# Adding scatters into four result rows per token in a mixture-of-experts block

**Trace summary.** The page is one execution under the profiler, slowest core; times in us unless marked ns, Lnnn a source line. Parts: engine busy times, 40 slices in busy tenths (PEclk is TensorE's granted clock), DMA queues, the critical chain, the costliest instruction groups (busy, mean ns, idle before and its releaser), DMA issues.

```text
span 1300.8 us, 22921 instructions
## 1 busy us (share of the span) xinstructions
PE 1261.6 (97%) x6367; PEld 725.4 (56%) x6367; DVE 837.4 (64%) x1771; ACT 740.1 (57%) x968; POOL 192.0 (15%) x373
## 2 busy tenths in 40 slices
PE   6999999999999999989999999999999999999995
PEld 6777788877777788865433333333333333333342
DVE  5837777667878555897455565555455555555578
ACT  4356452334554423113577777777677777777721
POOL 1000000000010100132122212221221221222100
PEclk9999999999999999999999999999999999999998
DMA  8832446669832551454789899999999999998396
GB/s 319 253 96 89 140 154 219 210 244 184 284 101 62 180 209 58 161 228 170 314 320 383 335 413 403 391 381 370 385 363 400 390 417 377 397 402 324 112 387 252
DMA packets 111603, 353.69 MB, mean 272 GB/s; under 512 B 20518, under 2 KB 59543, under 8 KB 85826
## 3 DMA queue, kind: packets, MB, share of 16 engines
q1 hardware_dynamic: 92642, 303.05, 63.6%
q0 software_dynamic: 18912, 50.01, 10.7%
HBM read 326.08 MB, written 47.21 MB: 287 GB/s over the span
## 4 chain that ended last, share of the span: by engine, by line
PE 79%; DVE 9%; DMA 7%; SPq 2%; issue 1%; ACT 1%; POOL 0%; ACTq 0%; DVEq 0%
PE bank L1244 25%; PE bank L1269 12%; PE bank L900 9%; PE bank L902 9%; PE bank L901 9%; DMA gu<-in_we_up 4%; PE bank L1231 3%; PE bank L1007 2%; PE bank L1254 2%; PE bank L1031 1%; DMA y_all<-y_rows 1%; PE bank L1133 1%; SPq L534 1%; DMA ada_first<-in_w_ada 1%; DVE x L2415 1%
## 5 line engine op out<-in xcount | busy, mean ns | idle before, releaser
L1244 PE MATMUL bank<-gu_use,x_t 128*64 128x512 f32 x1664 | 369.9, 597 | 0.0
L1595 ACT ACTIVATE gu_use<-gu 128x1024 f32 x208 | 209.1, 1058 | 57.3 <-PE bank L1244 32.4
L1244 PEld LDWEIGHTS bank<-gu_use,x_t 128*64 128x64 f32 x1664 | 115.2, 137 | 217.6 <-issue 217.4
L1588 ACT ACTIVATE down_use<-down 128x2048 f32 x103 | 190.9, 1901 | 0.0
L1269 PE MATMUL bank<-down_use,act_t 128*64 128x512 f32 x832 | 187.4, 592 | 0.0
L900 PE MATMUL bank<-h_hi,w_lo 128*128 128x512 f32 x432 | 173.9, 402 | 1.4 <-DVE w_lo L1745 1.4
L902 PE MATMUL bank<-h_hi,w_hi 128*128 128x512 f32 x432 | 168.7, 391 | 0.0
L2273 DVE COPY gu_use<-gu 128x1024 f32 x208 | 133.1, 691 | 55.3 <-PE bank L1244 41.8
L901 PE MATMUL bank<-h_lo,w_hi 128*128 128x512 f32 x432 | 168.4, 390 | 0.0
L1745 DVE TENSOR_TENSOR w_lo<-stream,w_hi 128x1024 fp32r<-128x1024 f32 x72 | 87.9, 1221 | 96.7 <-ACT w_hi L1361 96.6
L2239 DVE TENSOR_TENSOR pick<-slot_id,places 128x512 bf16<-128x512 f32 x53 | 36.7, 692 | 145.4 <-POOL columns L808 145.4
(11 more groups left out here) (345 smaller groups left out, 1721.6 us busy)
## 6 DMA issues: line engine op xcount, KB each, us to landing
gu<-in_we_gate SPq DMA_DIRECT2D x64, 1024.0 KB
gu<-in_we_up SPq DMA_DIRECT2D x64, 1024.0 KB
down<-in_we_down SPq DMA_DIRECT2D x64, 1024.0 KB
stream<-in_w_in SPq DMA_DIRECT2D x28, 1024.0 KB, 7.4
ada_w<-in_w_ada POOLq DMA_DIRECT2D x8, 2048.0 KB, 9.7
y_rows<-zeros SPq DMA_DIRECT2D x8, 2048.0 KB, 13.8
y_all<-y_rows SPq DMA_DIRECT2D x7, 2048.0 KB, 15.4
ada_first<-in_w_ada SPq DMA_DIRECT2D x16, 512.0 KB, 11.2
```

What stands on the lines that cost most here:

```text
L1244: last = nc.tensor.matmul(bank[item.par][rows, :], x_t[:, k, rows], gu_use[h][:, :, k, :], start=(k == 0), stop=(k == KD - 1))
L1588: nc.scalar.activation(down_use[h][:, :, :], down[:, bass.ds(slot, 1), :, :].rearrange("p o k n -> p (o k) n"), ACT.Copy).then_inc(down_ta ...
L1595: return nc.scalar.activation(gu_use[h][:, 1, ks, :], gu[:, bass.ds(slot, 1), 1, ks, :].rearrange("p o k n -> p (o k) n"), ACT.Copy)
```

**Starting point.**

| What | Value |
|---|---|
| median of 2 runs | 1303.59 us (1302.7 to 1304.47) |
| profiled execution, its own time | 1302.48 us |
| its span in the trace | 1300.8 us |
| PE (TensorE) busy | 1261.6 us, 97% |
| DVE (vector engine) busy | 837.4 us, 64% |
| ACT (ScalarE) busy | 740.1 us, 57% |
| POOL (GpSimd) busy | 192.0 us, 15% |
| HBM read, written | 326.08 MB, 47.21 MB |

**Reference program.**

```python
eidx = top 8 of 64 experts per token                  # group-limited, bias-corrected
w = s[eidx] / sum(s[eidx]) * 2.5
gate = sum(one_hot(eidx) * w)                         # [token, expert]
hg = einsum('nd,edf->nef', u, we_gate)                # 1024 -> 256
hu = einsum('nd,edf->nef', u, we_up)
act = silu(hg) * hu * gate[..., None]
routed = einsum('nef,efd->nd', act, we_down)          # 256 -> 1024
shared = (silu(u @ ws_gate) * (u @ ws_up)) @ ws_down
x = layer_norm(ALPHA * x + g2 * (routed + shared), ln2_g, ln2_b)
```

**Modification.** Each token has 4 result rows in place of 8: one for each parity of the item and each half of the partitions. The rows are cleared beforehand as they were, and each scatter adds into them (`compute_op=ALU.add`). A slot without a token is sent to a spill row of its own behind the result rows; no index is out of bounds any more. GpSimd makes a small copy before each scatter. At the end four loads of 2 MB, one per tile, go into four buffers; TensorE adds 2 of the 4 rows, the vector engine the others. The column of `table` that numbered a token's experts is gone, and so is the one that held their base, so that 5 columns are left of 7.

```diff
@@ -33,7 +33,7 @@
 CONV = 4
 NE = 64
 TOPK = 8
-BY_PE = 3
+BY_PE = 2
 EARLY = 2
 NG = 8
 EG = NE // NG
@@ -54,7 +54,9 @@
 RING = 4
 ITEMS = P
 SKIP = 4096
-COLUMNS = 7
+COLUMNS = 5
+SUMS = 4
+SPILL = SUMS * T
 PART = 16
 
 ITEM_E, ITEM_L, LOAD_E, LOAD_END = 0, ITEMS, 2 * ITEMS, 2 * ITEMS + NE
@@ -137,7 +139,7 @@
 
         bank = [ctx.enter_context(nc.psum_tensor(f"bank{b}", [P, 512], F32)) for b in range(8)]
         u_rows = nc.dram_tensor("u_rows", [T, D], F32, kind="Internal").ap()
-        y_rows = nc.dram_tensor("y_rows", [T * TOPK, D], F32, kind="Internal").ap()
+        y_rows = nc.dram_tensor("y_rows", [SPILL + 2 * P, D], F32, kind="Internal").ap()
         vectors = nc.dram_tensor("vectors", [4, D], F32, kind="Internal").ap()
         by_block = nc.dram_tensor("by_block", [2, D], F32, kind="Internal").ap()
 
...
@@ -560,9 +561,13 @@
 
                     part = 2 * b + (kind == "pr")
                     sp.wait_ge(zeros_ready, 1)
-                    for clear in ((0, 1) if part == 1 else (part,)):
+                    if part <= SUMS:
+                        clear = part - 1
                         sp.dma_start(y_rows[clear * T:(clear + 1) * T, :].rearrange("(j p) d -> p j d", p=P),
                                      bcast(zeros[:, :], 1, NT)).then_inc(rows_zeroed, 16)
+                    if part == SUMS:
+                        sp.dma_start(y_rows[SPILL:SPILL + 2 * P, :].rearrange("(j p) d -> p j d", p=P),
+                                     bcast(zeros[:, :], 1, 2)).then_inc(rows_zeroed, 16)
                 if (kind, b) == ("ga", 3):
 
                     sp.wait_ge(main_done, GROUP[("pr", KD - 1)] + 1)
@@ -671,23 +676,17 @@
                 sp.wait_ge(route_ready, 1)
                 sp.wait_ge(y_scattered[par], (pairs - 1) * 16)
             sp.wait_ge(route_ready, 1)
-            for n in range(2 * NT):
-                if n == 3:
+            results = y_rows[0:SPILL, :].rearrange("(a t p) d -> t p a d", a=SUMS, p=P)
+            for t in range(NT):
+                if t < NT - 1:
+                    sp.dma_start(y_all[t][:, :, :], results[t]).then_inc(y_in[t], 16)
+                else:
 
                     sp.wait_ge(gu_half, pairs * 4)
                     sp.wait_ge(route_ready, 1)
-                if n >= 4:
-                    sp.wait_ge(rest_read, n - 3)
-                if n in (4, 6):
-                    sp.wait_ge(rows_summed, n // 2 - 1)
-                results = y_rows[n // 2 * P * TOPK:(n // 2 + 1) * P * TOPK, :].rearrange("(p k) d -> p k d", k=TOPK)
-                first = n % 2 * TOPK // 2
-                if n < 2 * NT - 1:
-                    sp.dma_start(y_all[n % 4][:, :, :], results[:, first:first + TOPK // 2, :]).then_inc(y_in[n % 4], 16)
-                else:
-                    sp.dma_start(y_all[n % 4][:, 0:2, :], results[:, first:first + 2, :]).then_inc(y_in[n % 4], 16)
-                    sp.dma_start(y_all[n % 4][:, 2:4, :], results[:, first + 2:first + 4, :]).then_inc(y_end_in, 16)
-                if n == 3:
+                    sp.dma_start(y_all[t][:, 0:2, :], results[t][:, 0:2, :]).then_inc(y_in[t], 16)
+                    sp.dma_start(y_all[t][:, 2:4, :], results[t][:, 2:4, :]).then_inc(y_end_in, 16)
+                if t == 1:
                     sp.dma_start(ln2g_row[:, :], ln2_g.partition_broadcast(P)).then_inc(ln2_in, 16)
                     sp.dma_start(ln2b_row[:, :], ln2_b.partition_broadcast(P)).then_inc(ln2_in, 16)
             for t in range(NT - 1):
...
@@ -790,13 +788,15 @@
 
             def scatter(item):
                 projected = value_of(pool, item.n + 1)
+                wait(pool, y_out, projected)
+                wait(pool, scatter_begun, value_of(pool, item.n))
+                settle()
+                nc.gpsimd.tensor_copy(tmp_f[:, :].rearrange("p (t o) -> p t o", o=1),
+                                      place[:, 0:1, bass.ds(plan.entry(ITEM_E, 0), 1)]).then_inc(scatter_begun, 1)
                 pool.wait_ge(rows_stored, 16 * NT)
-                wait(pool, y_out, projected)
-                pool.reg_alu(last_result, last_result, T * TOPK - 1, ALU.min)
                 pool.indirect_dma_start(out=y_rows, in_=y_item[item.par][:, :], in_offset=None,
                                         out_offset=bass.IndirectOffsetOnAxis(ap=y_index[item.par][:, 0:1], axis=0),
-                                        bounds_check=last_result, oob_is_err=False
-                                        ).then_inc(y_scattered[item.par], 16)
+                                        compute_op=ALU.add).then_inc(y_scattered[item.par], 16)
 
             def expert_columns(item):
 
@@ -1315,13 +1315,10 @@
                         nc.tensor.matmul(o, shared_act_t[:, f, t * P:(t + 1) * P], shared_down[:, f, cols], start=(f == 0),
                                          stop=False)
 
-            def sum_rows(t, half):
+            def sum_rows(t, half, ks):
                 o, cols = sums(t, half)
-                for k in range(BY_PE if t < NT - 1 else TOPK // 2):
-                    last = nc.tensor.matmul(o, ident[:, :], y_all[2 * t % 4][:, k, cols], start=(t < EARLY and k == 0),
-                                            stop=False)
-                if half:
-                    last.then_inc(rows_summed, 1)
+                for k in ks:
+                    nc.tensor.matmul(o, ident[:, :], y_all[t][:, k, cols], start=(t < EARLY and k == 0), stop=False)
 
             def sum_last(t, half):
                 o, cols = sums(t, half)
@@ -1337,9 +1334,9 @@
             for t in range(NT):
                 if t == 2:
                     sum_shared(3)
-                pe.wait_ge(y_in[2 * t % 4], 16 * (2 * t // 4 + 1))
+                pe.wait_ge(y_in[t], 16)
                 for half in range(2):
-                    sum_rows(t, half)
+                    sum_rows(t, half, range(BY_PE))
                 if t == 0:
                     pe.wait_ge(spot_ready, 2)
                     pe.wait_ge(y_lo_ready, Y_PARTS + 2)
...
@@ -1660,6 +1657,7 @@
             for t in range(NT - 1):
 
                 act.wait_ge(sums_read, 2 * t + 2)
+                act.wait_ge(squares_out, AT_START + t)
                 nc.scalar.activation(passed[:, :], x1[:, t, :], ACT.Copy, scale=-1.0 / D,
                                      accum_out=tail_sums[:, t:t + 1]).then_inc(means_out, 1)
                 act.wait_ge(means_out, AT_START + t + 1)
...
@@ -2011,16 +2009,22 @@
                 V.tensor_copy(token_f[:, :], token_id[:, :])
                 V.tensor_copy(item_f[:, :], item_id[:, :])
                 link(V.tensor_copy(lane[:, :], slot_int[:, :]))
+
+                for par in range(2):
+                    base = slot_base[:, par:par + 1]
+                    link(V.tensor_scalar(base, item_f[:, :], HP - 0.5, float(T), ALU.is_gt, ALU.mult))
+                    link(V.tensor_scalar(base, base, float(SKIP + 2 * par * T), None, ALU.add))
+                    spill = slot_base[:, 2 + par:3 + par]
+                    link(V.scalar_tensor_tensor(out=spill, in0=base, scalar=-1.0, in1=item_f[:, :], op0=ALU.mult, op1=ALU.add))
+                    link(V.tensor_scalar(spill, spill, float(SPILL + par * P), None, ALU.add))
                 V.tensor_scalar(slot_id[:, :], lane[:, :], 1.0, None, ALU.add)
                 link(V.tensor_scalar(token_part[:, :], token_f[:, :], 1.0 / PART, 0.5 / PART - 0.5, ALU.mult, ALU.add))
                 link(V.tensor_copy(token_hi[:, :], token_part[:, :]))
-                V.tensor_scalar(hi_y[:, :], token_hi[:, :], float(PART * TOPK), -float(SKIP), ALU.mult, ALU.add)
                 link(V.scalar_tensor_tensor(out=token_lo[:, :], in0=token_hi[:, :], scalar=-float(PART), in1=token_f[:, :],
                                             op0=ALU.mult, op1=ALU.add))
-                V.tensor_scalar(token_y[:, :], token_lo[:, :], float(TOPK), -1.0, ALU.mult, ALU.add)
                 link(V.tensor_scalar(token_hi[:, :], token_hi[:, :], float(PART), -float(SKIP), ALU.mult, ALU.add))
                 for t in range(NT):
-                    for n, part in enumerate((token_hi, token_lo, hi_y)):
+                    for n, part in enumerate((token_hi, token_lo)):
                         last = V.tensor_scalar(table[:, t, :, n], ones[:, 0:NE], part[:, t:t + 1], None, ALU.mult)
                 link(last)
 
@@ -2165,10 +2169,6 @@
             V.scalar_tensor_tensor(out=weight[:, :, :], in0=weight[:, :, :], scalar=ROUTED,
                                    in1=bcast(route_sum[:, 1, :], 2, NE), op0=ALU.mult, op1=ALU.mult).then_inc(weight_ready, 1)
 
-            for t in range(NT):
-                V.tensor_tensor_scan(out=table[:, t, :, 3], data0=ones_e, data1=chosen[:, t, :], initial=token_y[:, t:t + 1],
-                                     op0=ALU.mult, op1=ALU.add)
-
             dve.wait_ge(ranks, 1)
             key, items_of, used = (to_column[:, n, :] for n in range(3))
```

(97 more changed lines are left out.)

**Predicted.** The prediction took TensorE and the DMA engines as both close to full in the expert loop, with transfers pacing it. 1303.6 + 28 for the loop - 14 for the end gave about 1318 us, range 1288 to 1362.

**After the run.** The kernel now needs 2.6% more time.

The changed kernel takes 1336.5 us (median of 2 runs, 1334.05 to 1338.95) against 1303.59 us before: ratio 1.0262, 95% interval 1.0232 to 1.0291. It is slower. The profiled execution's span grew from 1300.8 to 1337.2 us.

What follows compares the result with a forecast made beforehand.

Steps and rivals of the forecast that it cites:

- What bounds the loop: Expert loop: TensorE works mostly without a gap, DMA engines are 98 to 99% busy, and transfers already pace it.
- What the adding costs the DMA engines: Expert loop: 10 MB more writes and 26 MB of reads, priced like any transfer, some 93 us over 590 us.
- the prediction's way to 1291 us: Adding reads cost no engine time, the ring absorbs the 10 MB, only the end's gain is left; no chance given.
- How much of it TensorE feels: Expert loop: seven tenths of the added transfer time vanish, 28 us reach TensorE.
- the weight ring: Expert loop: four slots of weights that run ahead and were to hide seven tenths of the added transfer time.
- The end: After the loop: 8 MB loaded instead of 16, loads land before needed, fewer adds and identity matmuls; 14 us saved.
- Ahead of the loop: Before the expert loop: no time was forecast; fewer zeroed rows and table columns were said to lie beside the path.
- The rivals: Loop, from the experiments: GpSimd's work, copy and wait, or the scatter's latency before buffer reuse, cause the loss; no chance given.
- The prediction's other tail: Loop: a scatter outlasts the two items before its buffer is needed, every item waits, past 1350 us; no chance given.

**Why the prediction missed the size.**

The main cause of the 33 us: each of the 6,400 rows that the scatters add takes the DMA engines twice as long as a row that is written, in a loop whose middle 400 us already kept the DMA engines 98 to 99% busy, mostly with weights. With plain writes in place of the adding and all else of the change kept, the kernel took 1293.02 us, 0.65% faster than before; with the adding it took 1336.5. The prediction added 28 us for the loop and took off 14 for the end; by the traces the loop lost 41.3, the end gained 9.4, and 4.6 were lost ahead of the loop.

- **What bounds the loop.** The prediction said that TensorE and the DMA engines were both close to full. This was right. With half of the down weights left out of the loads (31 MB) and every scatter adding, the kernel took 1299.57 us and the loop fell from 659.8 to 621.7 us.
- **What the adding costs the DMA engines.** The prediction took the read of each added row to cost what any transfer of its bytes costs and came to 93 us of all 16 engines, with the empty slots' rows. The profile shows 89.5 us (10.7% of 1300.8 us against 17.1% of 1337.2). In the packet records a written row of 4,096 bytes takes 159 ns, and the median of the queue after is 327 ns, close to the 309 ns of an 8,192-byte weight packet; the difference of 168 ns for 6,400 rows on 16 engines is 67 us, and the queue's time fell by 68.6 us when only the adding was taken out. Packets of 4,096 bytes that took 300 ns or more number 229 before, 6,487 after, 3,315 with every second scatter adding and 207 with none. Writing each row a second time in place of adding it cost the queue 63.8 us. So the prediction's way to 1291 us, a read that costs the engines nothing, is ruled out. The Trainium skill, "DMA: Bandwidth & Descriptors", section "SDMA does more than copy", lists an add among the DMA engine's operations and describes it as an elementwise reduction of two streams; the trace, in which the packet of an added row takes about twice the time of a written one, fits two streams.
- **How much of it TensorE feels: the step that failed.** The prediction let seven tenths vanish where the weight ring runs ahead, so that 28 us reach TensorE. The loop lost 41.3 us, 46% of 89.5. The estimate had no row behind it, and the rows by stretch give the room: before the change the DMA engines' share was 0.92 over the 618.5 us of the loop, so some 49 us of it were free, but 27 of these lay in the last 100 us, after most weights had been loaded. Afterwards the share is 0.98 of 659.8 us, 13 us free. So 36 us went into free time. Some 12 more are the other queue's own time in the loop, which fell from 481.8 to 469.6 us by the packet records. The rest made the loop longer. How TensorE paid for it is in the same rows: 27 us are gaps, and 14 us are the same 3,182 matmuls at a granted clock of 0.97 in place of 1.00 (630.15 against 616.00 us busy), which the prediction did not price. The rows of empty slots alone do fit into the free time: as plain writes they took 21.5 us of the engines and cost the loop nothing that shows (620.2 against 622.2 us without them). The adding does only in part: of its 68.6 us 39.6 reached the loop. With every second scatter adding, the loop lost 19.5 us, so it costs the same from its first half on.
- **The end.** The prediction counted 14 us saved; the stretch behind the loop fell from 60.2 to 50.8 us, 9.4 us. With plain writes it is 48.4 us. There were three errors in it. The prediction set 52 row matmuls of the trace against 16 calls of the code, where each call makes two matmuls: 32 are left and not 16, so TensorE saves 7.8 us (15.5 against 23.3) and not 16, and after the change the chain runs through TensorE's row sums there. The loads of the result rows wait for the last adding scatter, which landed 6.07 us after its issue, at 1287.2 us; with plain writes the stretch is 2.4 us shorter. And the loads did not land before they were needed: the chain stands 12.35 us in a wait for one of them, where it stood 15.5 us before.
- **Ahead of the loop.** The prediction had nothing here. The loop began 4.6 us later. The change does not force this: with the same instructions ahead of it, the loop began at 622.3 us with plain writes and at 622.7 with every second scatter adding, but at 627.0 with half of the down weights left out. The rows by stretch, of the changed kernel and of the one before, show TensorE's granted clock (third number from the end):

```profile
580.00:594.00 14.00, 11.66 (x48) 7.36 (x48) 12.77 (x69) 2.98 (x5) 1.86 (x2) 0.88 0.86 344
594.00:600.00 6.00, 6.00 (x25) 4.32 (x24) 3.04 (x16) 0.00 (x0) 0.00 (x0) 0.60 0.54 180
```

```profile
580.00:594.00 14.00, 12.89 (x59) 8.59 (x60) 12.83 (x74) 2.97 (x5) 1.98 (x2) 0.88 0.85 338
594.00:600.00 6.00, 6.00 (x24) 3.25 (x24) 4.82 (x27) 0.62 (x2) 0.00 (x0) 1.00 0.57 209
```

  From 594 to 600 us the mean was 0.60 of full speed, so most of that time at the lower of the two levels (1.2 and 2.4 GHz), after a stretch in which TensorE was busy for 11.7 us of 14 where it was busy for 12.9 before. The busy time of that stretch does not decide it alone: with each row written twice TensorE was busy for only 10.98 us of the same 14, and the clock from 594 to 600 us was 1.00. What brought the clock down in this execution stays open.
- **The rivals.** A longer instruction on GpSimd (1614 ns an issue against 1005), a small copy ahead of each scatter and a longer way to landing (17.7 us against 10.6) are all real, and none counts in the loop: with less weight traffic all three stayed and the loop's loss went. The prediction's other tail, a scatter that outlasts two items, did not come: two items are some 24 us, the longest scatter took 21.2 us to land, and the vector engine has no wait for one in the loop.

Two things are open. Dropping the rows of empty slots from the adding scatters took 45.9 us off the queue's time but only 6.7 us off the loop. One guess is that empty slots lie together in an item, so that some of the 16 engines keep all their adding rows and each weight load waits for the slowest engine. The traces fit it: packets of 4,096 bytes of 300 ns or more are in flight during 306 us from 630 us on with all rows and during 299 us without those of empty slots, but 7.2 at a time on average in the first and 4.8 in the second, and the median time to landing stays (17.7 and 17.8 us). The trace does not tell packets by engine, so this does not show it. And writing each item's rows a second time, where nothing adds, cost the loop 45.5 us, more than the adding did. TensorE's waits for the vector engine's picks (the token and weight of each slot) were 13.3 us there against 1.7; how much of the loss is theirs was not separated.

**What to carry to other kernels.**

Here a DMA that adds into DRAM kept the DMA engines about twice as long as its byte count says (327 ns a row of 4 KB against 159): cost it by the queue's share of the DMA engines' time, not by the MB. In a loop in which weight loads keep the DMA engines 98% busy, a good part of it is paid for; here the shorter end gave 9.4 us, and 26 MB more of reads in the loop took 40. Work moved from a short tail into a long loop is only hidden if the engine that takes it has time to spare there. That free time is read from the rows of the whole loop, its ends too (0.92 over all of it here, 0.99 in the middle, 0.73 in the last 100 us), not from the depth of a ring. And where TensorE is full, a gap can cost more than its length, because the clock granted behind it can be lower (0.97 here over the loop).

**What was not expected of the hardware.**

The page's bytes do not hold the reads of adding transfers: the changed kernel and the one with plain writes both show 59.79 MB in the queue, and HBM reads of 317.69 MB, while the queue's share went from 12.4% to 17.1%. These are the lines of the changed kernel and of the one with plain writes.

```profile
HBM read 317.69 MB, written 39.87 MB: 267 GB/s over the span
```

```profile
HBM read 317.69 MB, written 39.87 MB: 277 GB/s over the span
```

The line on HBM is no measure of rows that a bounds check drops either: with the empty slots' rows dropped, the queue's bytes fell to 50.02 MB, but the line still says 39.87 MB written. A falling GB/s at a full DMA share (from 950 to 1050 us 388 GB/s at 0.99 before, 364 at 1.02 after) was the only sign of them on the rows by stretch.
